# Convolution layer: where the rows-out and rows-back transfers stand among the weight loads

**Profile.** How to read it: one execution, slowest core, us unless ns; L and a number is a source line. 1 busy time by engine, 2 the same in 40 slices (tenths; PEclk the granted TensorE clock), 3 DMA queues, 4 the chain that set the end, 5 groups by cost and what they waited for, 6 DMA issues and landing times.

```text
span 1932.5 us, 26732 instructions
## 1 busy us (share of the span) xinstructions
PE 1879.7 (97%) x11060; PEld 1608.9 (83%) x11060; DVE 1313.7 (68%) x1659; ACT 1027.9 (53%) x1243; POOL 5.0 (0%) x7
## 2 busy tenths in 40 slices
PE   9899999999999999999999999998999999999998
PEld 7688897788888888888968888896888898888886
DVE  3877778788885567765876666666666684667664
ACT  3437766767764555444426444565544554655442
POOL 0000000000000000000000000000000000000000
PEclk9999999999999999999999999999999999999999
DMA  8952226999945345656453555542455555346552
GB/s 315 340 186 66 66 76 226 362 317 313 310 150 193 132 153 164 206 185 206 138 159 128 200 195 178 192 137 88 153 196 196 175 196 195 133 132 195 199 193 76
DMA packets 232115, 358.47 MB, mean 185 GB/s; under 512 B 8090, under 2 KB 180027, under 8 KB 231740
## 3 DMA queue, kind: packets, MB, share of 16 engines
q1 hardware_dynamic: 231266, 356.50, 54.9%
q10 hardware_dynamic: 730, 0.27, 0.1%
HBM read 354.96 MB, written 1.79 MB: 185 GB/s over the span
## 4 chain that ended last, share of the span: by engine, by line
PE 87%; DVE 7%; ACT 3%; issue 1%; DMA 1%; SPq 0%; POOL 0%; ACTq 0%; DVEq 0%
PE bank L647 13%; PE bank L648 13%; PE bank L649 13%; PE bank L702 12%; PE bank L707 6%; PE bank L684 6%; PE bank L686 6%; PE bank L685 6%; DVE wlo L2070 2%; PE bank L943 1%; ACT whi L1505 1%; DVE ARENA L2790 1%; PE bank L1070 1%; PE bank L764 1%; PE bank L920 1%
## 5 line engine op out<-in xcount | busy, mean ns | idle before, releaser
L2070 DVE TENSOR_TENSOR wlo<-raw,whi 128x2048 fp32r<-128x2048 f32 x282 | 644.7, 2292 | 183.3 <-ACT whi L1505 181.7
L1505 ACT CAST whi<-raw 128x2048 fp32r<-128x2048 f32 x282 | 536.5, 1908 | 163.1 <-PE bank L649 114.1
L647 PE MATMUL bank<-whi,YH 128*128 128x512 f32 x816 | 322.0, 395 | 6.5 <-DVE YL L2594 4.3
L648 PE MATMUL bank<-wlo,YH 128*128 128x512 f32 x816 | 319.7, 392 | 0.0
L649 PE MATMUL bank<-whi,YL 128*128 128x512 f32 x816 | 319.2, 391 | 0.0
L684 PE MATMUL bank<-HH,whi 128*128 128x256 f32 (+1 forms) x928 | 283.5, 306 | 1.3 <-POOL HL L2976 0.9
L686 PE MATMUL bank<-HH,wlo 128*128 128x256 f32 (+1 forms) x928 | 276.2, 298 | 0.0
L685 PE MATMUL bank<-HL,whi 128*128 128x256 f32 (+1 forms) x928 | 276.1, 297 | 0.0
L702 PE MATMUL bank<-HH,whi 128*128 128x512 f32 x1024 | 245.2, 390 | 2.4 <-DVE HH L2176 1.9
L702 PEld LDWEIGHTS bank<-HH,whi 128*128 128x128 f32 x1024 | 191.0, 188 | 44.6 <-DVE HH L2176 4.2
L647 PEld LDWEIGHTS bank<-whi,YH 128*128 128x128 f32 x816 | 154.4, 189 | 39.6 <-DVE YL L2594 6.4
(11 more groups left out here) (405 smaller groups left out, 2072.4 us busy)
## 6 DMA issues: line engine op xcount, KB each, us to landing
raw<-in_ffn_w SPq DMA_DIRECT2D x128, 1024.0 KB, 5.4
raw<-in_ret_w_in SPq DMA_DIRECT2D x48, 1024.0 KB, 5.3
ARENA<-in_w_mod SPq DMA_DIRECT2D x23, 1024.0 KB, 8.7
raw<-in_hg_w_in SPq DMA_DIRECT2D x20, 1024.0 KB, 8.4
raw<-in_ret_w_out SPq DMA_DIRECT2D x16, 1024.0 KB, 4.9
raw<-in_moe_w_gate SPq DMA_DIRECT2D x26, 512.0 KB, 5.1
raw<-in_moe_w_up SPq DMA_DIRECT2D x26, 512.0 KB, 6.3
raw<-in_moe_w_down SPq DMA_DIRECT2D x12, 1024.0 KB, 7.8
```

Of the source, the lines that this page charges most:

```text
L647: pe.matmul(ps, lh, rh, start=start, stop=False)
L648: pe.matmul(ps, lh, rl, start=False, stop=False)
L1505: ac.copy(whi[i % NS][:, :], raw[place[i]][:, :]).then_inc(*whi_("w", i))
L2070: ve.tensor_tensor(wlo[i % NS][:, :], raw[place[i]][:, :], f32(whi[i % NS][:, :]), SUB).then_inc(*wlv("w", i))
```

**Timings so far.**

| what | value |
|---|---|
| median of 3 runs | 1937.94 us (1936.74 to 1938.38) |
| time of the profiled execution | 1934.09 us |
| span of the profile | 1932.5 us |
| TensorE matmul busy | 1879.7 us, 97% |
| VectorE busy | 1313.7 us, 68% |
| ScalarE busy | 1027.9 us, 53% |
| chain that ended last | PE 87%, DVE 7%, ACT 3%, issue 1%, DMA 1% |
| granted clock over the span | 0.99 |

**Reference program.**

```python
def conformer_conv_mixer(xn, pw1_w, pw1_b, dw_w, dw_b, ln_w, ln_b, pw2_w, pw2_b):
    h = xn @ pw1_w + pw1_b
    a, gate = jnp.split(h, 2, axis=-1)
    h = a * jax.nn.sigmoid(gate)
    h = lax.conv_general_dilated(          # each channel alone, 31 taps, causal
        h, dw_w[:, None, :].astype(h.dtype), window_strides=(1,),
        padding=[(CONV_WIDTH - 1, 0)],
        dimension_numbers=('NWC', 'WIO', 'NWC'),
        feature_group_count=D_MODEL) + dw_b
    h = layer_norm(h, ln_w, ln_b)
    h = jax.nn.silu(h).astype(xn.dtype)
    return h @ pw2_w + pw2_b
```

**Change tried.** The transfers of tile 3, of tiles 4 and 5, and of tiles 6 and 7 are issued ahead of loads 9, 10 and 11 of the layer; before, they stood ahead of loads 10, 11 and 13.

```diff
                 if i == base["conv"] + NR + 2:
                     quiet(BEFORE["conv"])
                     sp.dma_start(BO[0:1, :], I["conv_pw2_b_2"]).then_inc(*convc())
-                fs = {10: (3,), 11: (4, 5), 13: (6, 7)}.get(i - base["conv"], ())
+                fs = {9: (3,), 10: (4, 5), 11: (6, 7)}.get(i - base["conv"], ())
                 if fs:
                     rows_out(*fs)
                 for f in fs:
                     quads(f)
```

**Predicted.** TensorE was taken as bound by the convolution's chain: weight loads, splits, last sigmoid, last `HP` pair, taps. Landing, reads, load 10, split and sigmoid put `HP` 6 us late, nearly all kept: 1944 us, range 1940.5 to 1947.5.

**After the run.** Run time stayed within half a per cent, up by 0.16%.

| | before | after |
|---|---|---|
| median of 22 runs each, us | 1936.63 | 1940.01 |
| span of the profiled execution, us | 1932.5 | 1937.8 |

The changed kernel takes 1.0016 times the time of the kernel before, 95% interval 1.001 to 1.0022, or some 3.1 us more (1.9 to 4.3; the two medians differ by 3.4). The order of instructions is the same on every engine but SyncE.

The account below looks back on a forecast made before the run.

Parts of the forecast that it names:

- slower, through load 10 and the sigmoid: Convolution layer: load 10 waits for the second moved pair, delaying ScalarE's split, last sigmoid and `HP`; slower, chance 0.80.
- what is given to tiles 6 and 7 is worth nothing: Reads of tiles 6 and 7 ahead of TensorE's taps: only TensorE's wait goes; VectorE's taps end later anyway (999.00).
- rows land in 3.3 us: SyncE's queue ahead of load 10: rows out at 969.28 land in 3.3 us instead of 6.0, reads start near 972.5.
- load 10 leaves at 976.2: SyncE's queue: eight reads back issue in 3.64 us from near 972.5, then load 10 goes out; before, at 966.62.
- lands near 983.5: Load 10, behind 1.1 MB of reads, lands 7 to 8 us after leaving.
- `HP` 6 us late: Last `HP` pair, after split (1.91) and sigmoid (0.84), starts near 986.2 where it started at 979.90.
- strongest case for a kernel that ends not slower: Same queue: rows land in 2.5 us, load 10 in 5, `HP` only 2.5 late, some hidden; 1940 us, same within 0.2%.
- nearly all of it is kept to the end: After the last `HP` pair: VectorE's taps follow and take what they took, so nearly all the 6 us delay stays.

**Why the prediction was right in its mechanism and high in its size.**

**The cause.** The order of transfers made load 10 late, and that made the kernel about 3.1 us slower (ratio 1.0016, 1.001 to 1.0022). SyncE issues in order, so weight load 10 of the layer had to wait for tiles 4 and 5 of `HP` (its third pair; `HP` holds the convolution's inputs, value times sigmoid of the gate) to be computed, for their rows to land in DRAM and for eight reads back to be issued. ScalarE waited 10.44 us for it instead of 4.75. ScalarE's program has the split of item 10, the weights of that load, ahead of the last sigmoid, VectorE's last `HP` pair follows the sigmoid, and VectorE's 20.9 us of taps follow the pair and VectorE's own split of the item. The split of load 10 on ScalarE began 6.90 us later, measured from the start of the layer; some 2.3 of these were slack, in which the sigmoid had waited for TensorE before, and the pair starts 4.56 us later.

Five runs show it. Moving the transfers of tiles 4 and 5 alone gave 1.0022 (1.0011 to 1.0033) of the time before; moving those of tile 3 alone gave 1.0003, those of tiles 6 and 7 alone 1.0, each within some 0.0009. With ScalarE's split of item 10 behind the sigmoid and VectorE's behind its taps, the kernels with the old and the new order took 1933.56 and 1933.11 us, no difference beyond the noise. The profiles show the same more sharply: the last pair starts 51.46 or 51.47 us into the layer in the kernel before and wherever load 10 does not hold the sigmoid (tile 3 alone, tiles 6 and 7 alone, both orders with the splits moved), at 56.03 in the changed kernel and at 56.69 with tiles 4 and 5 alone.

**Forecast: slower, through load 10 and the sigmoid.** Right. The chain of work that ended last, in the profile after, runs through just these transfers.

**Forecast: what is given to tiles 6 and 7 is worth nothing, since VectorE ends later.** Right. Moving them alone took away TensorE's wait for the reads (1.33 us before the change) and left the time at 1.0 (0.9991 to 1.0009) of before.

**Forecast: rows land in 3.3 us, load 10 leaves at 976.2 and lands near 983.5, `HP` 6 us late.** This step failed: the landing of the rows, a term of the sum, was put too large. The 3.3 us were the median over 25 transfers, of which only five are stores of rows and twenty are the reads back. The lines of the kernel before, between 950 and 1000 us (count, size of one, median us from issue to landing), tell them apart:

```profile
ARENA<-hp_rows SPq DMA_DIRECT2D x20, 142.0 KB, 3.2
hp_rows<-ARENA SPq DMA_DIRECT2D x5, 144.0 KB, 7.0
```

So neither 3.3 nor the least value, 2.5, was a landing of a store: the five stores took 6.0 to 9.3 us, behind weight loads. With the queue emptied by the very change, the rows landed in 1.80 us. The reads began at 971.10 on the time scale of before (the times of after less 3.76) and load 10 left at 974.80, 1.4 us earlier than forecast. It then took 6.9 us where 7 to 8 were put. `HP` came 4.56 us late, not 6.3 (986.2 less 979.90).

The forecast's strongest case for a kernel that ends not slower, rows landed in 2.5 us and load 10 in 5, took the landing too slow and the load too fast. Its sum was wrong too: by its own terms `HP` would have been 3.3 us late, not 2.5. That its time, 1940 us, is the measured one is luck.

The Trainium skill, page "DMA: Bandwidth & Descriptors", section "Queues, rings and completion order", says that on each DMA engine the descriptors of a queue are consumed in ring order. The traces are in line with it: the same 144 KB of tile 3 came to their reads after 7.03 us (957.77 to 964.80) in the kernel before, behind two loads issued from 954.77 on, and after 2.32 us (961.53 to 963.85) in the kernel after, behind one that had been issued 3 us before.

**Forecast: nearly all of it is kept to the end.** Not borne out in the profiles, and it is the second failed step. Of 4.56 us, 1.69 were gone after the sums of squares, which ran partly at the low level of TensorE's clock (granted 0.5, that is 1.2 of 2.4 GHz) before and wholly at the high one after. Eight kernels of this layer were profiled, once each. A late fall of the clock, of some 3 us, stood in four of them, somewhere from TensorE's first totals over the channels to the end of the squares: before, tile 3 moved alone, tiles 6 and 7 moved alone, and the changed kernel with the splits moved. It cost 1.6 to 1.7 us each time. With that taken off, the lengths are 89.3 us in the first three, and the two kernels with the splits moved are equal to 0.01 us (88.82 less 1.69, and 87.13).

Whether this give-back belongs to the change or to the luck of one profile stays open. For the change speaks that the three profiles with a late `HP` pair (the changed kernel, tiles 4 and 5 moved alone, and the changed kernel with TensorE's idle time filled) had no late fall, and that the timed 3.1 us (1.9 to 4.3) are near 2.87, the difference with the give-back, and under 4.56, the one without. For luck speaks that the two kernels with the splits moved differed by 1.69 us in their profiles and by 0.45 us the other way in their medians. Filling the longer idle ahead of the taps with 52 matmuls did not decide it: in its profile the late fall did not return, but its times were some 2.5 us above the changed kernel's. The runs of the changed kernel do differ in their clock: in 17 of 22 it was 0.988 or 0.989 over the span, and they took 1939.10 to 1942.69 us; in the other five it was 0.992, and they took 1934.55 to 1937.07. So the 3.1 us are an average over executions in which the clock fell more and less.

The time before moved as well: the forecast stood on a median of 1937.94 from 3 runs, and 22 runs gave 1936.63. The measured 1940.01 is half a microsecond under the lower end of the range. With the measured 3.1 us added to 1937.94 it would have been 1941.0, just inside: what the forecast had wrong is the cost, 6 us against 3.1, and not the place of that end.

**What to carry to other kernels.**

In a queue that issues in order, a transfer that waits for compute holds every load behind it: before moving one ahead of a load, ask which event it waits for, and follow the load it now holds through each engine's program order up to the next thing that all wait for. A landing time to be used in a sum is taken from a transfer that had the same things ahead of it, not from the median of a group whose queue the change alters. And the cure was not in the queue. ScalarE's split stood ahead of a sigmoid that does not need it, which turned a late load into lost time; with it behind the sigmoid, the late load held nothing. VectorE's split stood ahead of taps that do not need it; with it behind them, the taps started 2.2 us earlier whatever the order of the transfers. Both together gave 0.9981 (0.9972 to 0.999) and 0.9982 (0.9973 to 0.9991) of the time before, with the new and the old order; neither was run alone.

**What the runs showed of the hardware.**

- An equal amount of idle time did not settle TensorE's clock. After 2.2 to 2.3 us of idle ahead of the taps the clock fell to 0.5 in the kernel before, with the transfers of tiles 6 and 7 moved alone and in the kernel before with the splits moved, and stayed at 1.00 with those of tile 3 moved alone and in the changed kernel with the splits moved. In the changed kernel, with 6.9 us of idle there, it fell while TensorE was still idle and stayed low for about 6.8 us; with that idle filled it did not fall in the layer. The late fall of the kernel before came while TensorE was at work: it was busy 4.91 of the 5 us from 1004 to 1009, and the granted clock was 0.50 from 1010 to 1013. The Trainium skill, page "TensorE: Matmul & The Clock Gate", section "What's actually happening", gives the clock two levels only, half and full; in the stretches here that lie between falls and rises the granted clock is 0.50 or 1.00, which agrees.
- A low stretch on TensorE cost nothing where VectorE's taps ended later (the fall at the taps in the kernel before), and its full 1.69 us where the sums of squares alone held the chain.
- The start of the layer shifted by 3.76 us between the profiles before and after, of programs that are alike up to there, more than the whole effect of the change; only lengths from an event inside the layer could be compared.
